# Conversions set behind the bank reads of each conv group, the conv output copied between the gates, a second read ahead of the first shift, an output norm in parts of 86

### What does this kernel compute?

```python
n = rmsnorm(h, g_pre_mix)                    # h: 272 x 2048
z = n @ w_in                                 # 2048 x 6592: conv columns, then RWKV columns
gate_b, gate_c, hx = split(z[..., :3072], 3)
y_conv = gate_b * causal_dwconv(gate_c * hx, conv_w)          # three taps
y_rwkv = rwkv7_group(z[..., 3072:], ...)     # token_shift, scan over 272 tokens, norm, bonus
                                             # y * (sigmoid(gd) @ g_up)
mix = concatenate([y_conv, y_rwkv]) @ w_out
h = h + rmsnorm(mix, g_post_mix)
...
```

### What does the change do?

In each slot in which a conv group ends, VectorE's `refill` now leaves its conversions out; the next slot, which starts with the bank read, does them together with its own. The copy `ych` of the second half moves on ScalarE from behind the eight gates to behind the sixth, and the subtraction `ycl` moves on VectorE from slot `P3`'s part of the convolution, done in `J3`, to the end of `J2`. After group 0 of `w_in`, VectorE reads group 1 and converts chunk 17 ahead of the first token shift. The output norm of `w_out` (258 tokens) is taken in three parts of 86 tokens in place of 128, 128 and 2; the other norms keep two parts of 128. Sqrt and reciprocal of all output norms are one instruction each.

```diff
 def token_parts(name):
-    return [(0, 0, P), (1, P, P)] + [(2, 2 * P, TOKENS[name] - 2 * P)] * (TOKENS[name] > 2 * P)
+    parts = -(-TOKENS[name] // P)
+    m = TOKENS[name] // parts
+    return [(b, m * b, m) for b in range(parts)]
...
-                    for b, _, m in token_parts(name)[1:]:
-                        b0 = 0 if b == 1 else b
-                        last = act.activation(root_column[0:m, b0:b + 1], ps[0:m, b0:b + 1, 0], ACT.Sqrt, scale=1.0 / D, bias=eps[0:m, 0:1])
-                    last.then_inc(root_ready, 1)
+                    b, _, m = token_parts(name)[-1]
+                    act.activation(root_column[0:m, 0:b + 1], ps[0:m, 0:b + 1, 0], ACT.Sqrt, scale=1.0 / D,
+                                   bias=eps[0:m, 0:1]).then_inc(root_ready, 1)
...
+            def conv_high(half):
+                act.wait_ge(yv_ready, half + 1)
+                act.activation(ych[:, TILE_HALF[half]], bg[:], ACT.Copy).then_inc(y_high, 1)
+
             def refill(s):
-                g = ENDED.get(s - 2)
-                if g in (9, 12):
-                    half = (g - 9) // 3
-                    act.wait_ge(yv_ready, half + 1)
-                    act.activation(ych[:, TILE_HALF[half]], bg[:], ACT.Copy).then_inc(y_high, 1)
+                if ENDED.get(s - 2) == 9:
+                    conv_high(0)
                 for n in USED[s]:
                     high(n + RING, n % RING)
...
                     act.activation(gatew[:, f], ps[:, f % 4, 0:LG], ACT.Copy, scale=vcol("ln_w", f)).then_inc(gate_read, 1)
+                    if f == 5:
+                        conv_high(1)
...
-                for b, _, m in token_parts(name)[1:]:
-                    b0 = 0 if b == 1 else b
-                    last = dve.reciprocal(inverse_column[0:m, b0:b + 1], root_column[0:m, b0:b + 1])
-                last.then_inc(column_ready, 1)
+                b, _, m = token_parts(name)[-1]
+                dve.reciprocal(inverse_column[0:m, 0:b + 1], root_column[0:m, 0:b + 1]).then_inc(column_ready, 1)
...
             z_read(0)
             lows(16, 1)
+            z_read(1)
+            lows(17, 1, 1)
             dve.wait_ge(vec_rest, 16)
             z_shift(0)
-            lows(17, 3, 1)
-            z_read(1)
-            lows(20, 1)
+            lows(18, 3, 2)
             z_shift(1)
...
+            def conv_low(half):
+                dve.wait_ge(yv_ready, half + 1)
+                dve.wait_ge(y_high, half + 1)
+                dve.tensor_tensor(ycl[:, TILE_HALF[half]], bg[:], ych[:, TILE_HALF[half]].bitcast(F32),
+                                  ALU.subtract).then_inc(y_low, 1)
...
-                    elif part == 2 and age == 2:
-                        dve.wait_ge(yv_ready, half + 1)
-                        dve.wait_ge(y_high, half + 1)
-                        dve.tensor_tensor(ycl[:, TILE_HALF[half]], bg[:], ych[:, TILE_HALF[half]].bitcast(F32),
-                                          ALU.subtract).then_inc(y_low, 1)
+                    elif part == 2 and age == 2 and half == 0:
+                        conv_low(0)
...
                 if convolve:
                     conv_rest(s)
-                for n in USED.get(s - 1, []):
+                if s in ENDED:
+                    return
+                for n in (USED.get(s - 2, []) if s - 1 in ENDED else []) + USED.get(s - 1, []):
                     low(n + RING, n % RING)
...
                     refill(s)
                     if 0 < c < LAST and l in (4, 5):
                         inverse_spread(c - 1, l - 4)
+                    if c == LAST and l == 2:
+                        conv_low(1)
                     if c == LAST and l == 3:
                         inverse_spread(c - 1, 0)
```

### What did one profiled run look like?

One profiled execution on the slowest core, in us unless ns is written; L12 is line 12 of the kernel. 1 busy time (PEld: TensorE's weight loads), 2 busy tenths in 40 slices (PEclk: granted clock), 3 DMA queues, 4 the chain that ended last, 5 costly groups with the idle time before them and its releaser, 6 DMA issues.

```text
span 2345.5 us, 52159 instructions
## 1 busy us (share of the span) xinstructions
PE 2321.4 (99%) x20796; PEld 2173.9 (93%) x20796; DVE 1529.6 (65%) x1966; ACT 1073.1 (46%) x1372; POOL 123.1 (5%) x156
## 2 busy tenths in 40 slices
PE   9999999999999999999999999999999999999997
PEld 9999999899999999998889999899888888888897
DVE  5588877748665656664444766558877877774444
ACT  5543344445444444343444556655444444444442
POOL 2000000013000000000000300012000000000000
PEclk9999999999999999999999999999999999999999
DMA  7543333354555555555555473364555555555553
GB/s 251 167 159 127 108 122 112 126 201 152 190 179 182 176 188 184 182 177 191 188 188 187 150 249 127 126 198 153 186 190 194 177 193 189 186 191 189 188 185 120
DMA packets 117104, 406.03 MB, mean 173 GB/s; under 512 B 12865, under 2 KB 20001, under 8 KB 116705
## 3 DMA queue, kind: packets, MB, share of 16 engines
q1 hardware_dynamic: 112080, 396.07, 51.1%
q10 hardware_dynamic: 4880, 7.82, 1.0%
HBM read 401.69 MB, written 2.15 MB: 172 GB/s over the span
## 4 chain that ended last, share of the span: by engine, by line
PE 94%; DVE 4%; issue 1%; ACT 1%; DMA 0%; DVEq 0%; ACTq 0%
PE ps L1756 24%; PE ps L1758 12%; PE ps L1760 11%; PE ps L1762 11%; PE ps L1761 11%; PE ps L1731 2%; PE ps L1732 2%; PE ps L1733 2%; PE ps L1945 2%; PE ps L1935 2%; PE ps L1936 2%; PE ps L1937 2%; PE ps L2301 1%; PE ps L2303 1%; PE ps L2302 1%
## 5 line engine op out<-in xcount | busy, mean ns | idle before, releaser
L973 DVE TENSOR_TENSOR wl<-raw,wh 128x1024 fp32r<-128x1024 f32 x743 | 909.4, 1235 | 679.1 <-ACT wh L556 678.7
L556 ACT ACTIVATE wh<-raw 128x1024 fp32r<-128x1024 f32 x743 | 777.5, 1058 | 910.3 <-PE ps L1758 358.7
L1760 PE MATMUL ps<-xh,wh 128*128 128x256 f32 (+2 forms) x2048 | 582.8, 285 | 2.1 <-DVE xl L1008 1.1
L1762 PE MATMUL ps<-xh,wl 128*128 128x256 f32 (+2 forms) x2048 | 580.8, 284 | 0.0
L1761 PE MATMUL ps<-xl,wh 128*128 128x256 f32 (+2 forms) x2048 | 580.4, 283 | 0.0
L1756 PE MATMUL ps<-x,wh 128*128 128x512 f32 x1280 | 448.3, 393 | 0.8 <-DVE wl L973 0.8
L1760 PEld LDWEIGHTS ps<-xh,wh 128*128 128x128 f32 x2048 | 387.6, 189 | 4.4 <-DVE wl L973 2.5
L1761 PEld LDWEIGHTS ps<-xl,wh 128*128 128x128 f32 x2048 | 387.7, 189 | 0.2
L1762 PEld LDWEIGHTS ps<-xh,wl 128*128 128x128 f32 x2048 | 387.1, 189 | 0.0
L1756 PE MATMUL ps<-act,wh 128*128 128x512 f32 x1056 | 369.7, 393 | 0.0
L1758 PE MATMUL ps<-x,wl 128*128 128x256 f32 x1280 | 357.1, 279 | 0.0
(11 more groups left out here) (306 smaller groups left out, 3122.8 us busy)
## 6 DMA issues: line engine op xcount, KB each, us to landing
raw<-in_gate_up SPq DMA_DIRECT2D x176, 512.0 KB, 3.7
raw<-in_down SPq DMA_DIRECT2D x176, 512.0 KB, 4.2
raw<-in_up SPq DMA_DIRECT2D x176, 512.0 KB, 4.1
raw<-in_w_in SPq DMA_DIRECT2D x103, 512.0 KB, 3.8
raw<-in_in SPq DMA_DIRECT2D x48, 512.0 KB, 4.2
raw<-in_w_out SPq DMA_DIRECT2D x32, 512.0 KB, 4.3
raw<-in_out SPq DMA_DIRECT2D x32, 512.0 KB, 3.8
bias<-bias_rows ACTq DMA_DIRECT2D x1, 4096.0 KB, 25.9
```

Of the source, the lines that this page charges most:

```text
L556: act.activation(wh[:, slot], raw[:, slot], ACT.Copy).then_inc(high_ready, 1)
L973: dve.tensor_tensor(wl[:, slot], raw[:, slot], wh[:, slot].bitcast(F32), ALU.subtract).then_inc(low_ready, 1)
L1760: pe.matmul(out, w_high, hi, start=(k == 0), stop=False)
L1762: last = pe.matmul(out, w_low, hi, start=False, stop=(k == 2 * per - 1))
```

### What were the times without the change?

| what | before |
|---|---|
| profiled execution; its span | 2347.47 us; 2345.5 us |
| TensorE busy | 2321.4 us (99%), granted clock 0.996 |
| VectorE busy; ScalarE busy | 1529.6 us (65%); 1073.1 us (46%) |
| VectorE conversion, L973 | 743 times, 1235 ns mean |
| `ycl` written, L1275 | from 441.07 us, for 1.23 us |
| first fill of `w_out` starts, L1935 | 442.40 us, after 1.97 us idle |
| output norm of `w_out`: Sqrt L580; reciprocal L1000 | 0.40 us in 2; 0.21 us in 2 |
| its rows spread over the partitions, L1794 | 2.68 us in 12 matmuls |

### What was predicted before the run?

TensorE, busy for 99% of the span, was taken as the bound, so only its waits could be won. The terms 2.0 + 1.1 + 0.5 + 0.9 + 0.3 = 4.8 us gave 2342.9 us, range 2341.2 to 2345.2 us.

### What happened to the run time?

New time over old: 0.9966, so close to no change.

The changed kernel takes 2340.55 us in the median of seven runs (2339.51 to 2340.79), against 2347.8 us before in the same comparison: a ratio of 0.9966 with a 95% interval of 0.9955 to 0.9976. It is faster by 7.25 us, 0.31%. The profiled execution took 2339.77 us.

The account below looks back on a forecast made before the run.

Parts of the forecast that it names:

- its first one: Whole kernel: TensorE is busy for 99% of the span, so the change can only win what TensorE waits for.
- The norm: Output norm of w_out in parts of 86: saves a Sqrt, a reciprocal and the small matmuls, mostly hidden; 0.3 us estimated.
- The conv output between the gates: Ahead of the first w_out fill: copy between gates, subtraction ending J2, so ycl is in time; 2.0 us go.
- The bank reads ahead of the conversions: Fills after groups 7 and 8: moving a conversion behind each read wins 1.1 us at cg, 0.5 us at hg.
- the expected loss: After group 8: two conversions delay VectorE, the 0.8 us tt wait grows; of 1.0 us, 0.5 us counted.
- The other four group ends: Remaining group ends in the mixer: TensorE did not wait there, so nothing is won.
- The early second read: Early, group 1's read and chunk 17's conversion come sooner: waits of 0.6 us for wl and 0.3 us for z go.
- The strongest rival: Six group ends: doubled conversions delay tt 1.2 us each, costing 7 us, 2351.8 us; slower by over 0.2% had chance 0.05.

### Why was the prediction wrong: the sum held for the waits and had no term for the clock?

**The main cause.** The step of the prediction that failed is its first one, that the change can only win what TensorE waits for. The 7.25 us came from two sources: shorter waits, and less time spent at half the clock inside busy time. In the pair of traces they are about equal: the idle time of TensorE fell by 3.9 us and its busy time by 3.8 us; of the latter 3.4 us are an estimate for the clock, half of the 6.8 us that the kernel before spent at a granted clock of 0.50 in the norm, where the changed kernel stayed at 1.00. Over the executions, the 75 before took 2348.0 us in the mean, the 4 of them with a mean clock of 0.998 took 2345.7 us, and the 12 after, all at 0.998, took 2340.3 us. So the clock made about 2.3 us or more and the waits at most about 5.4 us, since a fall of 3.4 us, worth an estimated 1.7 us, still hides at a mean of 0.998. The forecast of 4.8 us held 4.5 us of waits and nothing for the clock, and that puts the time below the range. That the 4.5 us lie so near the 4.0 us which the traces show outside the norm is in part luck: terms too large and too small cancel, as follows.

**The norm, forecast at 0.3 us: the mis-sized term.** It was priced as a saved Sqrt, a saved reciprocal and smaller matmuls, and the clock was not in it. In the two traces the stretch from the first one-column matmul to the tenth matmul of gate_up fell by 3.73 us, from 10.45 to 6.72, and 0.49 us of that were given back later. The greater part is the clock, 3.4 us by the estimate above, which leaves 0.3 us for the saved work, as forecast: 14 identical spare matmuls took 3.36 us at 0.50 and 1.76 us at 1.00. But that fall comes out anew in each execution (in the profile with the norm's part put back it lasted 3.4 us, with that part alone it was absent), so the pair of traces overstates it. Timed alone, the norm's part brought 1.1 us, with an interval that includes no gain at all (2346.55 against 2347.65 us); put back in the changed kernel it cost 1.2 us (2341.75 against 2340.55 us). By these medians its worth is about 1.1 us, of which 0.3 us were foreseen. The fall was to be seen in the profile before, whose windows show a granted clock of 0.89 over 540 to 545 us and 0.50 over 545 to 550 us; the prediction did not price it.

**The conv output between the gates, forecast at 2.0 us.** The mechanism was right: the low half was written ahead of the fill, and the wait of 1.97 us went. The traces show 1.66 us, since a new wait of 0.5 us for ScalarE's `kn` followed. Alone the move brought 3.3 us (2344.58 against 2347.89 us), and 6 of 11 executions then had a mean clock of 0.998, against 4 of 75 before. What that has to do with the wait is not shown. In one profile, of the kernel with the norm's part alone, the clock fell 1.3 us behind the wait; but spare matmuls that filled the wait up to 0.21 us of idle time brought nothing (2346.56 against 2346.55 us).

**The bank reads ahead of the conversions, forecast at 1.1 + 0.5 us.** The first read came out as forecast, 1.14 us. At the second the expected loss appeared: the wait for tt grew from 0.8 to 1.1 us, and 0.67 us were won. The other four group ends were put at nothing, and that missed too: at the group end in the third scan chunk 0.32 us were lost. VectorE's timeline after shows it.

```profile
309.00 0.70 DVE L1232 TENSOR_TENSOR bg<-ps,rstd 128x516 f32<-128x516 f32 x1 [0.88 <-PE ps L1946]
...
311.41 2.35 DVE L977 TENSOR_TENSOR wl<-raw,wh 128x1024 fp32r<-128x1024 f32 x2
313.68 0.68 DVE L1391 TENSOR_TENSOR tn<-tn,ps 128x512 f32<-128x512 f32 x1
```

VectorE stood still for 0.88 us ahead of the read, in a place where before it made a conversion, and then made two ahead of `tn`; `tn` and the product behind it (the `bg` update) came only 2.3 us earlier while TensorE was 3.1 us ahead. The product's copy on ScalarE and then `qb` and `kt` came late in turn, and TensorE, which had not waited there before, waited for `kt`:

```profile
319.27 0.27 PE L1954 MATMUL ps<-tt,qb 64*64 64x64 f32 x2 [0.25 <-ACT kt L811]
```

Another 0.30 us of the lead were lost ahead of this group end, in 64 matmuls of slot `gram` that are the same in both kernels. Before and after they read

```profile
301.98 1.98 PE L1997 MATMUL ps<-fac,bk 64*64 64x128 f32 x64
```

```profile
298.55 2.27 PE L2006 MATMUL ps<-fac,bk 64*64 64x128 f32 x64
```

This loss is not put down to the change: in the profiles of four variants that are the kernel before up to this point the same 64 matmuls took 2.00, 2.28, 2.54 and 2.96 us, the longest with a pause of 0.67 us that waits for nothing the profile shows.

**The early second read, forecast at 0.6 + 0.3 us.** It brought 1.39 us, besides 0.23 us of lead from the time before. The two recorded waits were counted as they stand, and that is too little. Before, TensorE's rows ran

```profile
61.54 0.29 PE L1761 MATMUL ps<-xl,wh 128*128 128x272 f32 x1
61.67 0.28 PE L1762 MATMUL ps<-xh,wl 128*128 128x272 f32 x1
62.57 0.39 PE L1760 MATMUL ps<-xh,wh 128*128 128x272 f32 x1 [0.62 <-DVE wl L973]
62.80 0.29 PE L1761 MATMUL ps<-xl,wh 128*128 128x272 f32 x1
```

Matmuls start 0.12 to 0.13 us apart there and last 0.28 us, since they overlap. From 61.67 to 62.80 us two starts took 1.13 us in place of 0.25: 0.88 us lost, where the recorded wait says 0.62.

**The strongest rival**, that the doubled conversions make VectorE late at all six group ends and cost 7 us, did not come: it showed at two of the six, for about 0.3 us each.

**What stays open.** Why the whole change had a mean clock of 0.998 in all 12 executions and the norm with the conv output in only 9 of 11 (with a fall in the profile of one of those nine) is not settled; the early read and the order of the conversions differ between them, and neither touches the norm. Nor is it shown that the clock held in all 12: the two that were profiled belong to the four shortest (2339.45 to 2339.77 us), and the other eight (2340.49 to 2340.83 us) took 1 us longer. Whether the merged Sqrt and reciprocal help the clock is open as well: with parts of 86, or of 96 and 66, and two instructions each, 5 of 20 executions had a mean clock of 0.996; with parts of 86 and one instruction each, with or without the spare matmuls, none of 22 had. The parts alone brought 3.1, 3.3 and 1.1 us, 7.5 in sum, so within the spread of the runs they add up.

### What carries over to other kernels?

Read the granted clock by stretch, in windows as short as 1 us, ahead of pricing a stretch of small matmuls: a fall hides in busy time and in no list of waits. Where it can fall, one trace is one draw; compare executions at equal mean clock to bound what the waits are worth, and count executions by clock to see the rest. Work that is moved behind another step no longer runs in the idle time that it filled before: ask what then follows it, and who waits for that.

### What did the runs show of the hardware?

- The same program had mean granted clocks of 0.995 to 0.998 in 75 executions, and its time went with them, from 2351.0 us (mean of two at 0.995) to 2345.7 us (mean of four at 0.998). The Trainium skill's page "TensorE: Matmul & The Clock Gate", in Part 1, calls the count of matmuls at the low clock at a kernel's start run-variable for the same kernel. The traces show such a variation inside the kernel: the fall came between 540.0 and 543.9 us in the norm, at 440.0 or 444.7 us in the scan, and lasted from 3.4 to 6.8 us.
- Windows of 1 us that lie inside a fall show 0.50 and those outside 1.00; values between stand only where a fall begins or ends. The same page of the Trainium skill says, in Part 1, of the ratio in the kernels measured for it that it takes two values only; here the traces agree.
- The clock fell where TensorE was recorded without idle time: in the norm before, from 540.26 to 548.63 us, the rows carry no wait at all. The table of states in Part 1 of that page of the Trainium skill sets the low clock behind idle time or as the default; in this norm the measurement shows it behind 18 one-column matmuls, six spare ones and the first row matmuls, and decides. (The ends of matmuls are modelled in these rows, so that a stretch without recorded idle time is not one at full load.)
- A recorded wait of TensorE of 0.62 us cost 0.88 us in starts of matmuls.
- The same 64 matmuls of slot `gram` in the third scan chunk took from 1.98 us to 2.96 us in five kernels that are the same up to there, all at a granted clock of 1.00; what stretches them is not shown.
